# A streaming-encoder block on 8 cores: the past tiles' cumulative log decays from two fp16 products instead of one fp32 product

## The chip, the cores and the metric

The kernel runs as one program on the 8 cores of one Trainium2 chip, without any exchange between them. Each core owns 512 of the 4096 frames (4 tiles of 128). The metric is the device time of the slowest core in microseconds; lower is better.

## The reference

Only the first of the three head groups, the gated linear attention, matters here. Its decays come from a low-rank path of the projection, are summed cumulatively within chunks of 64 frames, and carry a state from chunk to chunk:

```python
log_a = jax.nn.log_sigmoid((g_lr @ w_a2[l] + b_a[l]).astype(jnp.float32)) / GLA_TAU   # GLA_TAU = 16
...
b = jnp.cumsum(la, axis=2)
b_end = b[:, :, -1]
k_dec = k * jnp.exp(b_end[:, :, None] - b)
att = jnp.einsum('bnthk,bnshk->bnhts', q, k_dec)
intra = jnp.einsum('bnhts,bnshv->bnthv', att, v)
u = jnp.einsum('bnshk,bnshv->bnhkv', k_dec, v)
g_end = jnp.exp(b_end)
def step(state, xs):
    g_c, u_c = xs
    return g_c[..., None] * state + u_c, state
...
inter = jnp.einsum('bnthk,nbhkv->bnthv', q * g_end[:, :, None], s_prev)
return (intra + inter).reshape(B, S, H, dv)
```

The other two groups (sliding-window attention, cross-attention into 256 memory rows), the gates, the output projection and the two RMS norms are computed by the same program and are not touched by the change.

## The kernel before

**Two stages.** A core must know the recurrent state at the start of its own 512 frames. It gets it from the frames ahead of them, the "past tiles", of 128 frames each, taken backwards from the nearest: 15 rounds (`NEAR = 15`, i = 0 to 14), and 13 more far ones only if a flag says that some decay has not died out; in the profiled execution they are skipped. Then come the 4 own tiles, with all projections, attention and the output.

**Each engine has a written list.** Nothing is scheduled by a planner. Every engine (TensorE, ScalarE, VectorE, GpSimd, and SyncE for the DMAs) runs its own list in the order in which the code writes it, and semaphores (`past["la"]` and so on) hold an instruction until the other engine has come so far. So what stands ahead of an instruction on its engine delays it too.

**One round i of the past stage**, by engine, with the line numbers of the profile:

- VectorE: `past_low_rank` (L1304, `p_lr`), `past_lrT` (L1311), `past_low` (L1295, low half of x, 128x1024), then up to three blocks of the splitting of the weights into fp16 halves (L1208, L1218), then `past_la`: `la` (L1318), its first row put aside (L1323) and replaced by the running sum of the nearer tiles (L1325). After that a small mean (L1287), in two rounds of three another block of splitting (L1218), then `past_kdec` (L1343, L1345, L1347) and `past_nearer` (L1333).
- TensorE: the state sum of the tile before, `past_sum` (four parts, each three fp16 products of 128x512), with the transposition of `p_lr` (L1983) after the first part and the product `past_z` (`proj<-wa,lrT`) after the second; half of the next tile's projection (`past_project`, fp32, 128x272), then `past_cum`, which is the product that is changed (`proj<-la,after`), then the other half of the projection (`past_project_rest`). The products all go through the helper on L1888.
- ScalarE: `past_key` (L831), one piece of the weights' splitting or of their bounds (L799, L786), `past_log` (L839, L841, L843), `past_square` (L808), another such piece, `past_decay` (L850), `past_high` (L820).

`past_cum` multiplies the 128x128 triangle `after` (1/16 above the diagonal, and in its first row) with `la`; ScalarE takes the exponential of the result, VectorE multiplies the keys with it. The round closes on itself: `past_nearer(i)` gives the row that `past_la(i+1)` puts in. Rounds of i = 1, 4, 7, ... are called phase 1 below, i = 2, 5, 8, ... phase 2, i = 3, 6, 9, 12 phase 0: phase 0 has no splitting block between `la` and `past_kdec`, and a chain of small VectorE instructions for a weight group's scale (L1190 to L1200) after `past_nearer`. Round 14 is followed on TensorE by the first projection of an own tile (`proj<-W,hT_hi`), whose low half `hT_lo` VectorE copies (L1173) right after `past_la(14)`.

The own tiles already sum their decays in the new manner: `la_hi` (L1718), `la_lo` (L1720), and two products with `later16`. Between the past stage's round 0 and round 1, the same two buffers serve as room for the angles of the rotary embedding (L1424 to L1440).

## Time and profile before

| | us |
|---|---|
| median of 3 runs | 419.73 (419.37 to 424.28) |
| the profiled execution, its own time | 419.22 |
| its span, slowest core (core 1) | 417.5 |
| spans of the 8 cores | 415.0 to 417.5 |

The profile is one execution, seen on core 1. Its span is 1.7 us shorter than its time, which lies 0.5 us under the median. The past stage with its preparation takes the first 160 us of the span, the own tiles the rest.

### The profile page before, as it was taken

Reading aid. Unit: us, or ns where it says so; the run is one execution under the profiler, and the core shown is the slowest. Engines: PE = TensorE matmul, PEld = TensorE weight load, DVE = VectorE, ACT = ScalarE, POOL = GpSimd, SP = SyncE. Lnnn points to the kernel's source line nnn. Section 1 sums busy time; section 2 is a strip of 40 time slices with the busy share of each in tenths; the row PEclk is TensorE's granted clock in tenths of the full one; section 3 lists DMA queues with packets and bytes.
Section 4 is the critical chain, followed back from the end, with each engine's and each line's share of the span. In section 5 each row is a group of like instructions: output and inputs, shape, how many; then the busy total and the mean of one; then the engine's idle time right before and its main releaser. Section 6 shows DMA issues by size and latency. Waiting matters only on the chain.

```text
span 417.5 us, 6715 instructions; the slowest of 8 cores (415.0 to 417.5 us)
## 1 busy us (share of the span) xinstructions
PE 386.3 (93%) x2345; PEld 226.0 (54%) x2345; DVE 269.7 (65%) x679; ACT 218.2 (52%) x390; POOL 50.4 (12%) x118
## 2 busy tenths in 40 slices
PE   0997889999999899999999999999999999998993
PEld 0676555565556555476555556455654555455531
DVE  0692367878878789678627825674557478984542
ACT  1167386987778878664166743632243473632110
POOL 4111021121102110010020101110110100012000
PEclk9999999999999999999999999999999999999999
DMA  7999953484768432303022330000058021001102
GB/s 180 303 287 285 328 193 112 142 285 169 225 228 283 171 111 95 104 2 116 36 102 102 102 102 0 2 2 0 2 203 297 6 101 52 2 0 52 50 5 97
DMA packets 12201, 51.52 MB, mean 123 GB/s; under 512 B 1777, under 2 KB 3842, under 8 KB 10114
## 3 DMA queue, kind: packets, MB, share of 16 engines
q1 hardware_dynamic: 12162, 51.03, 37.1%
q8 instruction: 21, 0.34, 0.3%
q14 instruction: 18, 0.15, 0.1%
HBM read 48.92 MB, written 2.10 MB: 122 GB/s over the span
## 4 chain that ended last, share of the span: by engine, by line
PE 73%; DVE 8%; SPq 7%; issue 6%; ACT 2%; DMA 2%; DVEq 0%; POOLq 0%; POOL 0%; ACTq 0%
PE proj L1888 49%; PE score L1888 9%; PE turn L1888 4%; PE decay_ps L1888 3%; SPq L488 3%; DMA small<-core_masks 2%; PE kv_ps L1888 2%; SPq L457 2%; DVE W L1218 1%; PE turn L2274 1%; PE score L2118 1%; PE turn L1897 1%; ACT decay L850 1%; PE turn L2296 1%; DVE decay L1343 1%
## 5 line engine op out<-in xcount | busy, mean ns | idle before, releaser
L1888 PE MATMUL proj<-W,hT_hi 128*128 128x512 f16 (+1 forms) x448 | 125.7, 365 | 0.0
L1888 PE MATMUL proj<-W,hT_lo 128*128 128x512 f16 (+1 forms) x224 | 81.7, 365 | 0.0
L1888 PEld LDWEIGHTS proj<-W,hT_hi 128*128 128x128 f16 x448 | 42.3, 98 | 44.6 <-issue 3.1
L1888 PE MATMUL proj<-w_pk,hT_hi 128*128 128x272 f32 x128 | 34.9, 421 | 10.3 <-DVE w_pk L1389 10.3
L1888 PEld LDWEIGHTS proj<-w_pk,hT_hi 128*128 128x128 f32 x128 | 26.1, 206 | 16.5 <-issue 10.2
L1888 PEld LDWEIGHTS proj<-W,hT_lo 128*128 128x128 f16 x224 | 21.9, 98 | 23.2
L1888 PE MATMUL turn<-w_pk,hT_lo 128*128 128x272 f32 x112 | 28.1, 393 | 0.0
L619 POOL TENSOR_TENSOR small<-small 128x1 f32<-128x1 f32 x15 | 12.7, 847 | 120.4 <-DVE small L1287 120.4
L1888 PE MATMUL proj<-W 128*128 128x512 f16 x120 | 26.6, 379 | 0.0
L1218 DVE SCALAR_TENSOR_TENSOR W<-scratch,small,W 128x512 f16<-128x512 f32 (+1 forms) x40 | 25.8, 684 | 0.0
L1363 DVE SCALAR_TENSOR_TENSOR gates<-tanh_z,proj 128x512 f32<-128x512 f32 (+1 forms) x12 | 7.2, 598 | 25.8 <-ACT tanh_z L877 25.7
L877 ACT ACTIVATE tanh_z<-proj,small 128x512 f32<-128x512 f32 (+1 forms) x12 | 7.4, 616 | 31.1 <-PE proj L1888 30.9
L1888 PEld LDWEIGHTS turn<-w_pk,hT_lo 128*128 128x128 f32 x112 | 21.0, 190 | 4.8 <-issue 0.3
L1888 PE MATMUL score<-W,gqk 128*128 128x512 f16 x84 | 22.3, 380 | 1.0 <-issue 0.8
L808 ACT ACTIVATE tanh_z<-gates 128x1024 f16<-128x1024 f32 x15 | 15.6, 1042 | 11.7 <-DMA gates<-x_past 11.7
L786 ACT ACTIVATE W<-scratch,small 128x1365 f32<-128x1365 f32 (+3 forms) x15 | 19.8, 1318 | 0.5
L799 ACT ACTIVATE W<-scratch,small 128x512 f16<-128x512 f32 (+1 forms) x25 | 15.5, 670 | 6.9 <-DVE small L1196 6.9
L1888 PEld LDWEIGHTS proj<-W 128*128 128x128 f16 x120 | 11.5, 98 | 13.8 <-issue 0.6
L999 ACT ACTIVATE x_hi<-W 128x512 f16<-128x512 f32 x8 | 5.0, 626 | 25.6 <-DVE W L1634 19.9
L1888 PE MATMUL proj<-W,w_pk 128*128 128x512 f32 x40 | 17.9, 597 | 0.0
L1295 DVE SCALAR_TENSOR_TENSOR W<-gates,small,W 128x1024 f16<-128x1024 f32 x14 | 17.7, 1264 | 0.0
L820 ACT ACTIVATE W<-gates,small 128x1024 f16<-128x1024 f32 x14 | 16.0, 1144 | 0.7 <-POOL small L619 0.4
(336 smaller groups left out, 726.0 us busy)
## 6 DMA issues: line engine op xcount, KB each, us to landing
scratch<-w_group SPq DMA_DIRECT2D x4, 2048.0 KB, 11.6
gates<-x_past SPq DMA_DIRECT2D x15, 512.0 KB, 5.6
w_pk<-w_out SPq DMA_DIRECT2D x5, 1024.0 KB, 5.2
hT_hi<-x_past_t SPq DMA_DIRECT2D x8, 512.0 KB, 4.2
W<-w_group SPq DMA_DIRECT2D x2, 2048.0 KB, 14.9
W<-w_out SPq DMA_DIRECT2D x2, 2048.0 KB, 8.7
hT_lo<-x_past_t SPq DMA_DIRECT2D x7, 512.0 KB, 7.5
W<-w_mem SPq DMA_DIRECT2D x2, 1024.0 KB, 16.7
```

The source lines that it names most:

```text
L457: sp.dma_start(x_p[b], x_past[i]).then_inc(x_past_in[b], 16)
L488: sp.dma_start(dst, source).then_inc(memw_in[1], 16)
L619: g.tensor_tensor(p_rs[:, i % 2:i % 2 + 1], p_ms[:, i % 2:i % 2 + 1], minus_half[:, 0:1], ALU.pow)\
L786: a.activation(junk, raw_rooms[RAW[g][0]][:, begin:end], ACT.Abs, scale=g_top, accum_out=w_parts[:, g, part:part + 1]).then_inc(s["w_sum_s ...
L799: a.activation(w_hi(g)[:, k, :], raw(g)[:, k, :], ACT.Copy, scale=block_scale(g, k))\
L808: a.activation(square_junk, x_p[i % 2], ACT.Square, accum_out=p_ss[:, i % 2:i % 2 + 1])\
L820: a.activation(x_split[split_buf(i)][:, 0, :], x_p[i % 2], ACT.Copy, scale=p_rs[:, i % 2:i % 2 + 1])\
L877: a.activation(tanh_z[:, 0:width], ps[:, cols], ACT.Tanh, scale=unscale_half[:, g:g + 1])\
L1218: v.scalar_tensor_tensor(out=w_lo(g)[:, k, :], in0=raw(g)[:, k, :], scalar=block_scale(g, k), in1=w_hi(g)[:, k, :], op0=ALU.mult, op1=ALU. ...
L1295: v.scalar_tensor_tensor(out=buf[:, 1, :], in0=x_p[i % 2], scalar=p_rs[:, i % 2:i % 2 + 1], in1=buf[:, 0, :], op0=ALU.mult, op1=ALU.subtra ...
L1363: v.scalar_tensor_tensor(out=gates[:, n.p, at:at + width], in0=tanh_z[:, 0:width], scalar=1.0, in1=ps[:, cols], op0=ALU.add, op1=ALU.mult) ...
L1888: return t_.matmul(o, lhsT=l, rhs=r, start=first, stop=last)
```

## The change

`la` is split into a high and a low fp16 half, as in the own tiles: two VectorE instructions more in each past tile, after the first row has been replaced, and the fp32 product becomes two fp16 products that add up in the same bank. `after16` is an fp16 copy of `after`, made once by GpSimd. The semaphore `past["la"]` counts five steps for a tile instead of three. Since `la_hi` and `la_lo` are now in use during the past stage, the angles get their room in `k_twice`.

```diff
@@ GpSimd, set-up
             g.memset(after[0:1, :], 1.0 / GLA_TAU).then_inc(s["pads_set"], 1)
+            pool.wait_ge(s["pads_set"], 6)
+            g.tensor_copy(after16[:], after[:]).then_inc(s["pads_set"], 1)
@@ ScalarE, past_log
-                wait(act, q["la"], 3 * i - 2)
+                wait(act, q["la"], LA_STEPS * (i - 1) + 1)
@@ VectorE, past_la
-                dve.wait_ge(q["la"], 3 * i + 1)
+                dve.wait_ge(q["la"], LA_STEPS * i + 1)
                 v.tensor_copy(la_first, la[0:1, :]).then_inc(q["la"], 1)
-                dve.wait_ge(q["la"], 3 * i + 2)
+                dve.wait_ge(q["la"], LA_STEPS * i + 2)
                 v.tensor_copy(la[0:1, :], nearer).then_inc(q["la"], 1)
+                dve.wait_ge(q["la"], LA_STEPS * i + 3)
+                v.tensor_scalar(la_hi[:], la[:], LA_MIN, None, ALU.max).then_inc(q["la"], 1)
+                dve.wait_ge(q["la"], LA_STEPS * i + 4)
+                v.scalar_tensor_tensor(out=la_lo[:], in0=la[:], scalar=LA_MIN, in1=la_hi[:], op0=ALU.max,
+                                       op1=ALU.subtract).then_inc(q["la"], 1)
@@ VectorE, the angles' room
-            turns_f = la_hi[:].bitcast(F32)[:, 0:(TILES + 1) * ROPE_HALF].rearrange("p (t j) -> p t j", j=ROPE_HALF)
-            turns_i = la_lo[:].bitcast(I32)[:, 0:(TILES + 1) * ROPE_HALF].rearrange("p (t j) -> p t j", j=ROPE_HALF)
+            turns = k_twice[:].rearrange("p h a d -> p (h a d)")
+            turns_f = turns[:, 0:(TILES + 1) * ROPE_HALF].rearrange("p (t j) -> p t j", j=ROPE_HALF)
+            turns_i = turns[:, 2 * HD:2 * HD + (TILES + 1) * ROPE_HALF].bitcast(I32).rearrange("p (t j) -> p t j", j=ROPE_HALF)
@@ TensorE, past_cum
-                pe.wait_ge(past["la"], 3 * (i + 1))
-                mm(cum_ps, after[:], la[:], True, True).then_inc(past["sums"], 1)
+                pe.wait_ge(past["la"], LA_STEPS * (i + 1))
+                mm(cum_ps, after16[:], la_hi[:], True, False)
+                mm(cum_ps, after16[:], la_lo[:], False, True).then_inc(past["sums"], 1)
@@ TensorE, start
-            pe.wait_ge(s["pads_set"], 6)
+            pe.wait_ge(s["pads_set"], 7)
```

On VectorE, in a phase-2 round of the changed kernel, this stands in a row (changed kernel; L1322 is `la`, L1291 the mean, L1222 a block of splitting, L1352 the first step of `past_kdec`):

```order
L1322 SCALAR_TENSOR_TENSOR la<-proj,la_e 128x256 [waits past_sums,past_log]
L1327 COPY la_rows<-la 1x256 [waits past_la,past_nearer]
L1329 COPY la<-la_rows 1x256 [waits past_la]
L1331 TENSOR_SCALAR la_hi<-la 128x256 [waits past_la]
L1333 SCALAR_TENSOR_TENSOR la_lo<-la,la_hi 128x256 [waits past_la]
L1291 TENSOR_SCALAR small<-small 128x1 [waits past_rs,past_ss]
L1222 SCALAR_TENSOR_TENSOR W<-scratch,small,W 128x272 [waits w_hi_s]
L1352 TENSOR_TENSOR decay<-gqk,decay 128x256 [waits past_G,past_k,past_dec]
```

L1331 and L1333 are new; the rest stands in the same order as before, behind them.

On TensorE, in the round of an even i, before (the halves of the next projection around `past_cum`):

```order
L1888 MATMUL turn<-w_pk,hT_lo 128x272 x3
L1888 MATMUL proj<-la,after 128x256 [waits past_la]
L1888 MATMUL turn<-w_pk,hT_lo 128x272 x4
L1888 MATMUL score<-W,gqk 128x512 [waits past_xlo,past_kdec]
L1888 MATMUL score<-W,gqk 128x512 x2
```

and now:

```order
L1898 MATMUL turn<-w_pk,hT_lo 128x272 x3
L1898 MATMUL proj<-la_hi,after 128x256 [waits past_la]
L1898 MATMUL proj<-la_lo,after 128x256
L1898 MATMUL turn<-w_pk,hT_lo 128x272 x4
L1898 MATMUL score<-W,gqk 128x512 [waits past_xlo,past_kdec]
L1898 MATMUL score<-W,gqk 128x512 x2
```

The place of the product on TensorE is the same; it is two instructions of fp16 in place of one of fp32, and its wait is for two VectorE steps more.

## Rows read from the trace of the kernel before

**Rows 1.** The page: busy time by engine, and the granted clock in 40 slices.
```profile
PE 386.3 (93%) x2345; PEld 226.0 (54%) x2345; DVE 269.7 (65%) x679; ACT 218.2 (52%) x390; POOL 50.4 (12%) x118
...
PEclk9999999999999999999999999999999999999999
```

**Rows 2.** Busy time by stretch, second stretch the rounds: PE, PEld, DVE, ACT, POOL.
```profile
54.00:160.00 106.00, 101.04 (x443) 61.03 (x441) 84.84 (x223) 84.42 (x152) 16.19 (x32) 1.00 0.58 192
```

**Rows 3.** Tile `la`: who waited for its last step, over the whole run (us, times).
```profile
who waited for it (us, times):
  PEld proj L1888: 5.1, 9
...
  PE proj L1888: 1.4, 2
```

**Rows 4.** Timeline of round 5: start us, us, engine, line, tiles, [idle before <-releaser].
```profile
81.90 2.06 DVE L1218 SCALAR_TENSOR_TENSOR W<-scratch,small,W 128x512 f16<-128x512 f32 x3
...
83.89 0.41 DVE L1318 SCALAR_TENSOR_TENSOR la<-proj,la_e 128x256 f32<-128x256 f32 x1
...
84.72 0.28 DVE L1325 COPY la<-la_rows 1x256 f32<-1x256 f32 x1
84.92 0.13 DVE L1287 TENSOR_SCALAR small<-small 128x1 f32<-128x1 f32 x1
...
85.05 0.70 PE L1888 MATMUL proj<-la,after 128*128 128x256 f32 x2
...
85.59 2.00 PE L1888 MATMUL proj<-w_pk,hT_hi 128*128 128x272 f32 x8
85.79 0.38 ACT L850 ACTIVATE decay<-proj 128x256 f32<-128x256 f32 x1 [0.28 <-PE proj L1888]
86.20 0.43 DVE L1343 TENSOR_TENSOR decay<-gqk,decay 128x256 f32<-128x256 f32 x1 [0.48 <-ACT decay L850]
...
87.47 0.82 PE L1888 MATMUL score<-W,gqk 128*128 128x512 f16 x3
...
87.67 0.21 DVE L1304 TENSOR_SCALAR p_lr<-proj,small 128x16 f32<-128x16 f32 x1
```

**Rows 5.** Timeline of an own tile: the same two VectorE steps, and their two products.
```profile
219.68 0.29 DVE L1718 TENSOR_SCALAR la_hi<-la 128x256 f16<-128x256 f32 x1
...
220.01 0.42 DVE L1720 SCALAR_TENSOR_TENSOR la_lo<-la,la_hi 128x256 f16<-128x256 f32 x1
...
228.04 0.27 PE L1888 MATMUL decay_ps<-la_hi,later 128*128 128x256 f16 x1
228.15 0.27 PE L1888 MATMUL decay_ps<-la_lo,later 128*128 128x256 f16 x1
228.26 0.17 PE L1888 MATMUL kv_ps<-halves,la_hi 128*128 128x2 f16 x1
```

**Rows 6.** Timeline of rounds 2 and 12, two of the six with a cover.
```profile
60.35 0.28 DVE L1325 COPY la<-la_rows 1x256 f32<-1x256 f32 x1
...
61.19 0.59 PE L1888 MATMUL proj<-la,after 128*128 128x256 f32 x2
...
61.62 2.00 PE L1888 MATMUL turn<-w_pk,hT_lo 128*128 128x272 f32 x8
...
61.82 0.38 ACT L850 ACTIVATE decay<-proj 128x256 f32<-128x256 f32 x1
...
143.22 0.28 DVE L1325 COPY la<-la_rows 1x256 f32<-1x256 f32 x1
...
144.42 0.38 ACT L850 ACTIVATE decay<-proj 128x256 f32<-128x256 f32 x1 [0.43 <-PE proj L1888]
```

**Rows 7.** Timeline of round 14 and the first own projection.
```profile
159.29 0.67 DVE L1173 COPY hT_lo<-turn 128x1024 f16<-128x1024 f16 x1
...
160.11 0.39 PE L1888 MATMUL proj<-W,hT_hi 128*128 128x272 f16 x2
```

**Rows 8.** Timeline of the start: GpSimd's last set-up step, TensorE's first product, the DMA wait.
```profile
5.36 0.20 POOL L590 MEMSET after<- 1x128 f32 x1
...
10.26 5.33 PE L1888 MATMUL proj<-w_pk,hT_hi 128*128 128x272 f32 x11 [10.26 <-DVE w_pk L1389]
...
38.18 2.18 PE L1888 MATMUL score<-W 128*128 128x256 f32 x9 [1.75 <-DMA small<-core_masks]
```

More of the change, by code:

```diff
@@ L175, in build_kernel @@
         after = sb("after", [P, P])
+        after16 = sb("after16", [P, P], F16)
         la_rows = sb("la_rows", [1, 2, GLA_KW])
@@ L410, in build_kernel @@
         G_SUM, G_OUT, GT_PS, STATE_PS, STATE_IN = 1, 5, 9, 10, 11
+        LA_STEPS = 5
         proj_ps = [sem(f"proj_ps{g}") for g in range(NG)]
@@ L1331, in past_nearer @@
                 dve.wait_ge(q["dec"], i + 1)
-                dve.wait_ge(q["la"], 3 * i + 3)
+                dve.wait_ge(q["la"], LA_STEPS * i + 3)
                 v.scalar_tensor_tensor(out=nearer, in0=cum_ps[0:1, :], scalar=GLA_TAU, in1=la_first, op0=ALU.mult,
@@ L1987, in past_z @@
                 pe.wait_ge(q["lrT"], i + 1)
-                wait(pe, q["la"], 3 * i - 2)
+                wait(pe, q["la"], LA_STEPS * (i - 1) + 1)
                 wait(pe, q["dec"], i)
```

## Prediction, made before the changed kernel ran

> **What bounds the kernel now.** I read the page first: TensorE is busy for 386.3 of 417.5 us, at the full clock (2.4 GHz) in every slice [rows 1]. A reader would conclude that only TensorE's work counts, and the change shortens that work. So the next view is the busy time by stretch: in the rounds of the past stage, 54 to 160 us, TensorE is busy 101.0 of 106.0 us, VectorE 84.8 and ScalarE 84.4 [rows 2]. Three engines that are all fairly full, and work that hops between them, mean that the order of the hops may decide, so the third view is who waited for `la`: TensorE's weight load did, 9 times, its matmul twice [rows 3]. Those nine are rounds 1, 5, 6, 7, 8, 10, 11, 13 and 14. The timeline of round 5 shows how such a round closes [rows 4]: VectorE is late with `la` because three blocks of splitting end only at about 83.9; L1325 starts at 84.72 and ends at 85.00; the product starts at 85.05, takes 0.70, ScalarE's exponential starts at 85.79, `past_kdec` at 86.20, TensorE's next state sum at 87.47, VectorE's next `p_lr` at 87.67. Nothing in this chain had been ready earlier than its predecessor by more than 0.3 us. From `p_lr` VectorE goes on without a long stop to the next `la`. So this is a loop through VectorE, and everything put between `la` and the exponential lengthens the round.
>
> **What the two new VectorE steps cost.** The same two instructions with the same shapes stand in the own tiles: 0.29 and 0.42 us, starting 0.33 us apart [rows 5]. Behind L1325, which takes 0.28, `la_lo` is finished at 0.04 + 0.29 + 0.04 + 0.42 = 0.79 us after `la` was finished before. The hops of 0.04 are from the same rows (219.68 + 0.29 = 219.97, next start 220.01). All of it lies ahead of the product in the list, so none of it can be covered by VectorE's own order.
>
> Here a rule of the Trainium skill may be set against the rows. Its page "VectorE: DVE Perf Modes", section "The TRN2 errata", gives a fixed cost of 58 cycles plus one cycle for each element, divided by the speed-up of the mode; as an estimate from that page the two steps would take 186 and 314 cycles, 0.19 and 0.33 us, and the total below would be about 2.5 us smaller. The rows have 0.29 and 0.42; the same section's measured form for a two-input fp32 operation, N + 151 cycles, gives 0.424 us and agrees with the second. The sum goes by the rows.
>
> **What the product gives back.** In fp32, after a wait, it runs 0.70 us to its end, and the next product starts 0.54 us after it [rows 4]; where TensorE doesn't wait, the next product starts 0.43 us after it [rows 6]. The fp16 pair of the own tiles: the second product starts 0.11 us after the first and ends 0.27 later, so the pair ends at 0.38, and the next starts at 0.22 [rows 5]. That pair had its weights loaded ahead; after a wait I allow 0.01 more, 0.39. The pair is thus 0.31 us quicker to its end and takes 0.21 us less of TensorE.
>
> **A tight round** therefore grows by 0.79 - 0.31 = 0.48 us on the path to ScalarE's exponential. On TensorE's path (wait 0.79 longer, 0.21 less work) the second half of the projection is 0.58 us later; in round 5 its last product could be followed at about 87.41, and the state sum started at 87.47 [rows 4], so TensorE arrives 0.52 us late against VectorE's 0.48. I take 0.50. There are 7 such rounds (5, 6, 7, 8, 10, 11, 13), in all of which the exponential starts 1.07 us after L1325 does (84.72 to 85.79 in round 5): 7 x 0.50 = 3.5 us.
>
> **A round with cover.** In rounds 1, 2, 3, 4, 9 and 12 the exponential starts later than that, 1.20 to 1.48 us after L1325 (round 2: 60.35 to 61.82; round 12: 143.22 to 144.42 [rows 6]). In rounds 2, 3, 9 TensorE is still busy with the projection when `la` is ready; in round 1 ScalarE is. The new distance is 1.07 + 0.48 = 1.55 us, so these rounds grow by what is missing: in the order given 0.07, 0.08, 0.16, 0.35, 0.09 and 0.35, together 1.1 us. The cover is used up in all six.
>
> **Round 14.** Behind `past_la(14)` VectorE copies `hT_lo` (159.29 to 159.96), and the first own projection starts at 160.11 [rows 7]. Start to start, L1325 to the next unheld instruction takes 0.20 us (84.72 to 84.92 [rows 4]) and would take 0.32 + 0.33 + 0.35 = 1.00, so this copy, and with it the own projection, is 0.8 us late. Nothing is given back here, since the projection waits for the copy and not for the sum.
>
> **What costs nothing.** Round 0: VectorE's later work there ends in the memory tiles' products, which wait until 38.18 for a DMA [rows 8]; ahead of it VectorE and ScalarE have 0.2 to 0.5 us to spare after the shift, by a chain of small steps that I followed in the timeline. If that cover is gone, up to 0.6 us come on top. The GpSimd copy of `after`: its set-up ends at 5.56, TensorE starts at 10.26 for want of weights [rows 8], a 128x128 copy more can't be seen. The moved room of the angles changes no order. In the rounds, the mean and the splitting block behind `la` shift by 0.79 too, but VectorE stands idle for 0.48 us ahead of `past_kdec` [rows 4], and that itself moves by 0.48: 0.2 us of cover stays. After round 14 TensorE runs its list with hardly a stop, and all that it waits for starts after the rounds, so a delay at 160 us is a delay at the end.
>
> **Sum.** 3.5 + 1.1 + 0.8 = 5.4 us, on the execution's own time of 419.2: 424.6 us. The median of the runs is 0.5 higher than this execution; the forecast stays on the execution. In per cent it is +1.3, which is within the 2% (8.4 us) that the measurement of this kernel can tell from no change.
>
> **Rivals.**
>
> (a) *TensorE decides.* By the page it is the full engine (93%), and 14 products x 0.21 us are saved: 419.2 - 3.0 = 416.2 us. For it speaks TensorE's 101 of 106 us in the rounds [rows 2]. Against it: in seven of the rounds the product waits for `la` already [rows 3], and the other six have covers of 0.4 us or less. It needs VectorE's 0.79 us to vanish. A gain above 2% would have to find 8.4 us where only 3 can be saved.
>
> (b) *The steps are cheaper than in the own tiles or partly covered*, by a margin I haven't seen: with 0.59 us in place of 0.79, a tight round grows by 0.28 to 0.3, the covered ones by 0.3 in sum, round 14 by 0.6: 2.0 + 0.3 + 0.6 = 2.9 us, 422.1 us. This is also what the cited formula of the Trainium skill would give.
>
> (c) *The pair gives nothing back* and the loop pays for each step in full. Mechanism: after a wait for VectorE, the fp16 pair with its weight load gets to its end no sooner than the fp32 product, because most of that time is a fixed latency. Then a tight round costs 0.79 (5.5 us), the covered ones 0.31 more each (1.1 + 1.9 = 3.0), round 14 0.8: 9.3 us, 428.5 us, over the 2%. With the covers absent as well, 14 x 0.79 = 11.1 us, 430.3 us. It decides from 8.4 us on, 0.60 us a round. Against it: 0.27 us for one product in the own tiles [rows 5] where the fp32 one shows 0.70 after its wait.
>
> (d) *The change doesn't do what it says*, for instance the far rounds come to be run because the flag falls otherwise with rounded halves. The time would jump by tens of us. No row bears on it; I take the flag as unchanged and give this 1%.
>
> **How the numbers follow.** Chances: the forecast with its own spread (423 to 426.5) 68%, (b) and less 12%, (a) 7%, (c) or more 12%, (d) 1%. The unknown sizes are the pair after a wait (0.31 back, or as little as 0.1: +2.6 us), the covers, and round 0 (up to 0.6). A range from 421.8 to 428.0 takes in (b) and most of the way to (c) and leaves out (a) and the far part of (c). Faster by over 2%: 1%. Slower by over 2%: 11%, which is (c) and (d) nearly whole. Within 2%: 88%.
>
> **What the profile of the changed kernel would show.** Right: the product's start waits for `la_lo` in at least 12 of the rounds 1 to 14; from L1325's successor's start to the exponential's start 1.5 to 1.6 us in nearly every round; VectorE +0.71 us of busy time a round; TensorE's busy time lower by some 0.2 us a round and its idle time higher; the first own projection at about 165.5 us in place of 160.1; the stretch from there to the end unchanged within 0.5 us. Wrong: if the distance from L1325 to the exponential is 1.8 us, the pair gave nothing back (c); if it is unchanged at 1.1, the steps are covered (a); if the own tiles' stretch becomes shorter, something there had been waiting for the past stage's clockwork and I have missed it.

## The result, and the profile after the change

The changed kernel took 430.08 us (429.23 to 430.28 in three comparable runs), the kernel before 420.69 in the runs beside it: ratio 1.0226, 95% interval 1.0169 to 1.0283. So it is slower; whether by more than 2% isn't settled, since the interval reaches to both sides. A fourth run took 452.89 us with a mean clock of 0.88 to 0.94 on cores 0 to 3, and such runs, of any kernel, are left out here and below. The forecast was 424.6 with a range up to 428.0, so the kernel is slower by 9.4 us where 5.4 were forecast, and outside the range. The profiled execution took 429.23 us; its slowest core, 5, has a span of 427.5.

The first view that answers why isn't the page but the span and the granted clock by core (four of eight shown):

```profile
core 1: 423.2 us, clock 0.997
core 2: 421.9 us, clock 0.997
...
core 5: 427.5 us, clock 0.985
core 6: 422.0 us, clock 0.995
```

The three fastest cores, 1, 2 and 6, are 5.7, 5.6 and 5.5 us longer than in the kernel before (417.5, 416.3, 416.5). Their clock is about that of before, 0.995 to 0.997 (0.998 and 0.999). The five other cores have a lower clock (0.985 to 0.993) and are 423.4 to 427.5 us long. The time of the kernel is that of its slowest core. So there are two questions: whether the 5.6 us are made as forecast, and what takes the rest.

**The step's own cost.** Round 5 on core 2, against [rows 4]:

```profile
83.51 0.41 DVE L1322 SCALAR_TENSOR_TENSOR la<-proj,la_e 128x256 f32<-128x256 f32 x1
...
84.33 0.28 DVE L1329 COPY la<-la_rows 1x256 f32<-1x256 f32 x1
84.65 0.29 DVE L1331 TENSOR_SCALAR la_hi<-la 128x256 f16<-128x256 f32 x1
...
84.97 0.43 DVE L1333 SCALAR_TENSOR_TENSOR la_lo<-la,la_hi 128x256 f16<-128x256 f32 x1
...
85.46 0.28 PE L1898 MATMUL proj<-la_hi,after 128*128 128x256 f16 x1 [0.87 <-DVE la_lo L1333]
...
85.58 0.27 PE L1898 MATMUL proj<-la_lo,after 128*128 128x256 f16 x1
...
85.89 0.38 ACT L854 ACTIVATE decay<-proj 128x256 f32<-128x256 f32 x1 [0.76 <-PE proj L1898]
```

From L1329 (L1325 before) at 84.33 to ScalarE's exponential at 85.89 are 1.56 us; before they were 1.07, and 1.55 was forecast. `la_lo` ends at 85.40, the first product of the pair starts 0.06 later and the second ends at 85.85, 0.39 after the first one's start. The column of idle time shows that the pair waits for L1333 (0.87 us). The same tile's view over the whole run, against [rows 3], core 5:

```profile
who waited for it (us, times):
  PEld proj L1898: 15.2, 13
  ACT decay L854: 11.9, 13
  PE proj L1898: 9.7, 11
```

TensorE's weight loads had waited for `la` 9 times, 5.1 us in all; for `la_lo` they wait 13 times, 15.2 us. The exponentials of rounds 1 and 14 lie 105.9 us apart before (cores 1 and 2), and 111.5 us now on cores 2 and 6. Round by round, core 2 against core 1 of before, rounds 2 to 14 grow by 0.11, 0.20, 0.71, 0.50, 0.49, 0.48, 0.49, 0.09, 0.49, 0.48, 0.66, 0.48 and 0.47 us. The forecast was 0.08, 0.16, 0.35, 0.50 four times, 0.09, 0.50, 0.50, 0.35, 0.50 and, in round 14, 0.48 on the exponential. Only rounds 4 and 12 miss, by 0.36 and 0.31. The first own projection starts at 164.65, 111.82 us behind the exponential of round 1; before it was 105.86 (54.25 to 160.11 [rows 7]). From it to the end are 257.3 us on core 2 and were 257.4 before.

**Round 4 and round 12.** On core 2, VectorE in round 4, and ScalarE and GpSimd in round 12:

```profile
74.73 0.40 DVE L1322 SCALAR_TENSOR_TENSOR la<-proj,la_e 128x256 f32<-128x256 f32 x1
...
75.59 0.28 DVE L1327 COPY la_rows<-la 1x256 f32<-1x256 f32 x1 [0.46 <-DVE la L1322]
```

```profile
137.80 0.99 POOL L623 TENSOR_TENSOR small<-small 128x1 f32<-128x1 f32 x1 [7.17 <-DVE small L1291]
...
138.87 1.15 ACT L824 ACTIVATE W<-gates,small 128x1024 f16<-128x1024 f32 x1 [0.34 <-POOL small L623]
...
142.09 0.28 PE L1993 MATMUL turn<-ident,p_lr 128*16 128x128 f32 x1 [1.45 <-DVE p_lr L1308]
```

In round 4 the copy L1327 starts 0.46 us after `la` is there, and nothing in the profile holds it; elsewhere this hop is 0.1. The gap is the same on all cores and wasn't there before. In round 12 ScalarE's scaling waits 0.34 us for GpSimd's scale, which the mean (L1291, behind the two new steps) releases 0.8 us later than before (1.22 us after the start of the row copy L1329, where it was 0.42). ScalarE goes on from there to `x_hi`, VectorE waits for `x_hi` before `p_lr`, and TensorE for `p_lr` 1.45 us, where it was 1.14. The prediction had named these 0.79 us of delay and taken them as covered by VectorE's idle time; it had not looked at ScalarE's.

**The rest: TensorE's clock.** The page's clock row, against that of [rows 1]; each digit is a slice of 10.7 us:

```profile
PEclk9998989999999989999999999999999999999998
```

Four slices have an 8 where the kernel before has a 9: those from 32, 53 and 150 us on, and the last, which is the fall behind the program's last work that every core of either kernel shows. The same core in windows of 4 us, and core 2 beside it (the number behind the x of POOL is the granted clock):

```profile
core 2: us, PE busy (x) PEld busy (x) DVE busy (x) ACT busy (x) POOL busy (x), PEclk, DMA share, GB/s
38.00:42.00 4.00, 4.00 (x21) 3.51 (x20) 0.00 (x0) 1.75 (x4) 0.00 (x0) 1.00 0.96 298
56.00:60.00 4.00, 3.96 (x17) 2.32 (x16) 3.79 (x10) 3.57 (x7) 0.00 (x0) 1.00 0.74 247
148.00:152.00 4.00, 3.44 (x16) 1.84 (x15) 3.35 (x13) 2.27 (x5) 0.90 (x2) 1.00 0.00 0
...
core 5: us, PE busy (x) PEld busy (x) DVE busy (x) ACT busy (x) POOL busy (x), PEclk, DMA share, GB/s
38.00:42.00 4.00, 4.00 (x13) 3.25 (x14) 0.00 (x0) 1.98 (x5) 0.00 (x0) 0.65 0.91 275
56.00:60.00 4.00, 4.00 (x12) 2.31 (x11) 1.70 (x5) 2.15 (x5) 0.57 (x2) 0.57 0.05 17
148.00:152.00 4.00, 4.00 (x11) 2.21 (x11) 3.60 (x10) 3.43 (x8) 0.01 (x1) 0.57 0.42 131
```

Cut finer, the clock is 0.50 (1.2 GHz) for 3.4 us at a time, and 1.00 (2.4 GHz) on both sides of it. There are three places: at 36 to 43 us in the products of the memory rows (cores 0, 3, 4, 5), at 53 to 60 in round 1 (the same four), at 144 to 152 in round 12 (cores 0, 5, 7). Cores 1, 2 and 6 have none, and in the profile of before no core has any. What TensorE did just before, on core 5:

```profile
37.91 8.83 PE L1898 MATMUL score<-W 128*128 128x256 f32 x32 [2.55 <-DMA small<-core_masks]
...
55.32 0.28 PE L1898 MATMUL proj<-la_hi,after 128*128 128x256 f16 x1 [2.00 <-DVE la_lo L1333]
...
55.55 3.15 PE L1898 MATMUL proj<-w_pk,hT_hi 128*128 128x272 f32 x8
```

```profile
36.66 7.17 PE L1898 MATMUL score<-W 128*128 128x256 f32 x32 [1.68 <-DVE memT_k L1283]
...
52.63 2.00 PE L1898 MATMUL proj<-w_pk,hT_hi 128*128 128x272 f32 x8
```

Ahead of the second fall it had waited 2.00 us for `la_lo` (1.20 for `la` before), and ahead of the third 0.87 for `la_lo` and 1.45 for `p_lr` (0.08 and 1.14 before): these waits the change has lengthened. Ahead of the first it had waited 2.55 us for the DMA of the masks, and this wait can't be put down to the change. [rows 8] shows 1.75 us for core 1 of the kernel before, but its other cores wait up to 2.45 us there, with no fall behind it:

```profile
35.63 7.17 PE L1888 MATMUL score<-W 128*128 128x256 f32 x32 [2.45 <-DVE memT_k L1279]
```

The wait ends with the masks on some cores and with the memory tiles (`memT_k`) on others, and by core it is 1.26 to 2.45 us in the kernel before and 1.26 to 3.59 in the changed one (two executions of each). What a fall costs is read from the two cores: 32 memory products take 8.83 us in place of 7.17 (+1.66), the exponential of round 2 comes 9.30 us after that of round 1 in place of 7.68 (+1.62; the eight projection products 3.15 in place of 2.00), and that of round 12 comes 10.68 after that of round 11 in place of 9.56 (+1.12). That is 4.4 of the 5.6 us between cores 5 and 2. Another 1.25 are there before the first fall: core 5's masks land later (its products start at 37.91, core 2's at 36.66), which differs between cores in the kernel before too.

### The profile page after: what moved, and what is told of

The parts are those of the page before. It is cut to its first block, busy times and chain, and to the rows that moved or that the text cites. A ratio compares the mean times of both kernels' runs of the same rounds, so it can differ in the third digit from the quotient of the medians.

```text
span 427.5 us, 6746 instructions; the slowest of 8 cores (421.9 to 427.5 us)
## 1 busy us (share of the span) xinstructions
PE 387.5 (91%) x2345; PEld 224.6 (53%) x2345; DVE 280.6 (66%) x709; ACT 219.5 (51%) x390; POOL 49.2 (12%) x119
## 4 chain that ended last, share of the span: by engine, by line
PE 58%; issue 27%; DVE 7%; POOL 3%; DMA 2%; ACT 1%; POOLq 0%; DVEq 0%; SPq 0%; ACTq 0%
PE proj L1898 44%; PE score L1898 5%; POOL small L623 2%; PE decay_ps L1898 2%; DMA w_pk<-w_past 2%; PE kv_ps L1898 1%; PE score L2129 1%; PE turn L2285 1%; PE turn L1907 1%; PE turn L2307 1%; PE turn L1898 1%; ACT W L824 1%; POOL small L633 1%; DVE cos_sin L1437 0%; DVE W L1264 0%
## 5 line engine op out<-in xcount | busy, mean ns | idle before, releaser
L1222 DVE SCALAR_TENSOR_TENSOR W<-scratch,small,W 128x512 f16<-128x512 f32 (+1 forms) x40 | 25.8, 686 | 0.0
L1898 PE MATMUL score<-W 128*128 128x256 f32 x64 | 16.1, 413 | 2.7 <-DMA small<-core_masks 2.5
```

The source lines that it names most:

```text
L1222: v.scalar_tensor_tensor(out=w_lo(g)[:, k, :], in0=raw(g)[:, k, :], scalar=block_scale(g, k), in1=w_hi(g)[:, k, :], op0=ALU.mult, op1=ALU. ...
L1898: return t_.matmul(o, lhsT=l, rhs=r, start=first, stop=last)
```

## The experiments

Theory A: the step's own cost is as forecast, about 5.5 us, and the rest is the falls of TensorE's clock, which follow its long waits. Its rivals are that the pair gives nothing back (the prediction's (c), which has the right size), and that the falls are the chip's doing and not the change's. The kernels of a group ran on one chip, and its runs of the kernel before are given with each.

**1. The two steps with the fp32 product.** VectorE makes `la_hi` and `la_lo`, and nobody reads them in the rounds.

```diff
-                mm(cum_ps, after16[:], la_hi[:], True, False)
-                mm(cum_ps, after16[:], la_lo[:], False, True).then_inc(past["sums"], 1)
+                mm(cum_ps, after[:], la[:], True, True).then_inc(past["sums"], 1)
```

> The changed kernel with its two new VectorE steps (la_hi, la_lo), but the cumulative product again the one fp32 product of la, which waits for all five steps. Nothing is left out. Theory A (the loop through VectorE pays for the steps, the pair gives 0.31 us back, and on top TensorE's clock falls on some cores in the longer waits, about 1.6 us a fall): cores without a fall come to 416.3 + 9.3 = 425 to 426 us, the exponential starts 1.86 us after L1325's successor in every late round, falls on several cores, the time 429 to 433 us. Rival B (the pair gives nothing back and that is the whole 10 us): cores without a fall come out as in the changed kernel, 422 us, time about 430.

Measured: 433.13 us in the one comparable run, beside 421.48 and 420.97 of before. The exponentials of rounds 1 and 14 are 115.1 us apart on core 0, 9.2 more than before and 3.6 more than with the pair. So the pair gives back about what was forecast, and (c) is refuted. Cores without a fall are 424.3 to 426.5 us long. The longest, 430.1 to 431.4, are cores 1, 5 and 6, and these three show falls, each at 56 to 61 us and once before it (at 32 to 44).

**2. The pair without the two steps.** `la_hi` and `la_lo` are constants, so the decays aren't computed from the inputs.

```diff
-        LA_STEPS = 5
+        LA_STEPS = 3
-                v.tensor_scalar(la_hi[:], la[:], LA_MIN, None, ALU.max).then_inc(q["la"], 1)
...
+            g.memset(la_hi[:], -20.0).then_inc(s["pads_set"], 1)
+            g.memset(la_lo[:], 0.0).then_inc(s["pads_set"], 1)
```

> The fp16 pair alone: la_hi and la_lo are constants (-20 and 0) set once at the start, the two VectorE steps are left out, so the cumulative decays are not computed. Theory A: the path from la to the exponential is 0.31 us shorter than before in the seven tight rounds, TensorE has 0.21 us less in the others: 2 to 3 us less than before on every core, 413 to 415 us by core, no fall of the clock in the rounds, time 416 to 418. Rival B: the pair ends no sooner after a wait: time as before, 419 to 420. Rival C (the clock falls since the fp16 pair gives TensorE less to do): falls appear here too and the time is above 419.

Measured: 422.11 us in one comparable run (421.48 and 420.97 of before). The exponentials are 103.6 us apart on core 1, 2.3 less than before, as theory A has it, and that core is 412.8 us long. But cores 4, 5 and 7 show falls between 138 and 147 us, in round 12 (10.68 us from the exponential before it on core 7, 8.99 on core 1), and cores 2 and 5 near 40; core 5, the slowest, is 420.4 long, and the gain is gone. The pair alone, too, leaves TensorE idle for longer: it waits 1.45 us for `p_lr` in round 12, against 1.14 before. In round 1, where TensorE waits 1.21 us as before, no core has a fall. Core 5's fall near 40 us begins in a wait of 4.61 us for the masks and lasts 6.8 us.

**3. TensorE's waits filled.** fp16 products without use (128 x 240, read by nobody) go into its queue where it waits.

```diff
+            def fill(n, i=0):
+                pe.wait_ge(past["k"], i + 1)
+                pe.wait_ge(past["lr"], i + 1)
+                for _ in range(n):
+                    mm((proj[0], turn[1])[i % 2][:, PAST_COLS:512], after16[:], fill_rhs, True, True)
...
+                if 0 < i < NEAR:
+                    fill(12 if i == 1 else 5 if i % 3 else 2, i)
                 pe.wait_ge(past["la"], LA_STEPS * (i + 1))
```

> The changed kernel with idle work on TensorE in its longest waits: 12 fp16 products of 240 columns into unused PSUM columns ahead of the memory values, 12 ahead of the cumulative product of round 1, 5 (phase 0: 2) ahead of it in the other rounds, 5 ahead of the transposition of p_lr in rounds 4, 7, 10, 13. Nothing is left out. Theory A: the falls of the clock go on nearly all cores, the cores without a fall stay at 422 to 423, the slowest core comes down to them, time 424 to 426. If the clock has no part in the 5 us that the prediction missed, the time stays at 429 to 430.

Measured: 427.71 us (ratio 1.0142, 1.0106 to 1.0179). One fall on one core, at 34 to 38 us, ahead of the place of the first filling; the cores are within 421.3 to 425.7 us, and the exponentials 111.8 apart, as in the changed kernel. Work that computes nothing seems to make the kernel faster, though the interval still touches that of the changed kernel; experiments 5 and 6, on one chip, settle it. The two executions that weren't profiled show cores with a clock of 0.992, so the falls became fewer here and didn't end.

**4. The nearer row by a product of its own.** GpSimd splits it, and VectorE's two row copies go.

```diff
+                g.tensor_copy(rows16[0:1, :], nearer).then_inc(q["rows"], 1)
+                g.tensor_tensor(rows16[32:33, :], nearer, rows16[0:1, :], ALU.subtract).then_inc(q["rows"], 1)
...
-                v.tensor_copy(la_first, la[0:1, :]).then_inc(q["la"], 1)
-                v.tensor_copy(la[0:1, :], nearer).then_inc(q["la"], 1)
...
+                    mm(cum_ps, ones16[:], rows16[:], True, False)
+                mm(cum_ps, after16[:], la_hi[:], i == 0, False)
```

> The changed kernel, but the sum of the nearer tiles is no longer put into row 0 of la: GpSimd makes its two fp16 halves off the path and a third fp16 product over 33 rows adds them, issued while VectorE still splits la. The two row copies (0.64 us) leave VectorE's chain. Nothing is left out. Theory A: from the start of la to the last step 1.2 us in place of 1.11 before and 1.9 in the changed kernel, pair 0.31 quicker, so a tight round is 0.1 to 0.2 us shorter than before: cores at 414 to 417 us, no falls in the rounds, time 417 to 420. If the loop through VectorE isn't what sets the rounds, the time stays near 424 or above.

Measured: 423.48 us (ratio 1.0045, 1.0007 to 1.0084): the fastest form of the change, and still not faster than before. The exponentials are 107.3 us apart, 4.3 less than in the changed kernel and 1.4 more than before; a time of 417 to 420 us and no fall in the rounds had been expected. Core 2 shows one in round 12, and core 3 one at 38 us. Round 8 on core 7 shows a part of what was missed:

```profile
102.61 0.39 POOL L658 CAST rows<-la_rows 1x256 f16<-1x256 f32 x1 [1.13 <-DVE la_rows L1351]
...
103.07 0.66 POOL L660 TENSOR_TENSOR rows<-la_rows,rows 1x256 f16<-1x256 f32 x1
...
103.45 1.37 DVE L1312 SCALAR_TENSOR_TENSOR W<-gates,small,W 128x1024 f16<-128x1024 f32 x1
```

GpSimd's two row operations run beside VectorE's, and `x_low` (L1312) takes 1.37 us where it takes 1.26 without them, so 0.1 us a round. Five rounds (4, 7, 10, 12 and 13) are 0.26 to 0.40 us longer than before, for a cause that wasn't followed, and the others up to 0.13 shorter or 0.11 longer.

**5. The changed kernel once more**, unaltered, on another chip, as everything from here on; in this group the kernel before has a median of 420.31.

> The changed kernel once more, unaltered, beside the kernel before on the same chip. Theory A (the step's own cost is +5.5 us, the rest is TensorE's granted clock falling to half for some 3.5 us at a time after its waits for the DMA of the masks, for la_lo in round 1 and in round 12): 428 to 431 us in the runs without disturbance, the cores without a fall of the clock 421 to 424 us long and those with two or three falls 425 to 428; the exponentials of rounds 1 to 14 lie 111 to 112 us apart on a core without falls; the falls are at the same three places, though perhaps on other cores. Theory B (the falls belonged to one execution, and the 430 has another cause): no falls at these places, and the cores still 425 to 428 us long.

Measured: 429.52 us (ratio 1.0241, 1.0187 to 1.0294). Core 1 has no fall, is 422.0 us long, and its exponentials are 111.6 apart. The others have falls at the same three places: five cores at 36 to 44 us, six at 52 to 61, six at 142 to 153. Core 3, one of five with all three:

```profile
38.00:42.00 4.00, 4.00 (x13) 3.23 (x12) 0.00 (x0) 1.19 (x4) 0.00 (x0) 0.63 0.96 292
54.00:58.00 4.00, 4.00 (x12) 2.31 (x11) 1.74 (x6) 2.19 (x5) 0.86 (x2) 0.57 0.14 29
147.00:151.00 4.00, 4.00 (x12) 2.62 (x11) 2.90 (x9) 2.72 (x6) 0.63 (x2) 0.60 0.40 131
```

The slowest, core 2 with 428.6 us, had 0.50 for 7 us at the first place. The waits there are 2.00 to 2.45 us on the five cores with a fall and 1.26 to 1.99 on the three without.

**6. More filling**: 22 products ahead of the memory rows (12), 16 in round 1 (12), 6 and 3 in the other rounds (5 and 2), 9 ahead of four turns of `p_lr` (5).

> The changed kernel with short fp16 products without use (128 x 240, results never read) put in TensorE's queue where it waits: 22 ahead of the memory values (12 in e3_filled), 16 ahead of the pair in round 1 (12), 6 in the other tight rounds (5), 3 in covered ones (2), and 9 ahead of the turn of the low rank in rounds 4, 7, 10 and 13 (5). Nothing else is changed. Theory A: the waits of TensorE where the clock fell are gone, so no core shows a fall between 30 and 160 us, the cores lie within 3 us of each other, and the slowest is 422 to 425 us; time 424 to 426. Where the products are too many, they push the exponential back: the spacing of rounds 1 to 14 then is above 112 us. Theory B (falls don't hang on what TensorE did before): one to five cores show falls as in the changed kernel, 428 to 431.

Measured: 427.2 us (ratio 1.0187, 1.0154 to 1.022), all four runs between 426.55 and 427.48, where the unfilled kernel of experiment 5 took 428.36 to 431.5 on the same chip. In the profiled execution no core shows a fall anywhere between 28 and 228 us, and all eight are within 422.5 to 424.8 us. In the three others, one or two cores have a clock of 0.991 or 0.992 and are 425.1 to 425.7 us long, so falls haven't ended altogether. The expected 424 to 426 was missed for two reasons: the 9 products came in the way (exponentials 112.8 us apart, 1.3 more), and a run takes some 2 us more than its slowest span, which the expectation had left out. What TensorE still waited for in the rounds, core 5 (us in total, times, longest):

```profile
PE turn L1993 <- DVE p_lr L1308: 2.6, 3, 1.4
PE proj L1898 <- DVE la_lo L1333: 2.0, 7, 0.5
```

against 9.7 us in 11 waits for `la_lo`, the longest 2.0, on core 5 of the changed kernel.

**7 and 8. The nearer row by an fp32 product of one row**, without GpSimd; 8 with filling.

```diff
+                    pe.wait_ge(past["la"], LA_STEPS * i + 1)
+                    mm(cum_ps, row_ones[:], nearer, True, False)
                 pe.wait_ge(past["la"], LA_STEPS * (i + 1))
-                mm(cum_ps, after16[:], la_hi[:], True, False)
+                mm(cum_ps, after16[:], la_hi[:], i == 0, False)
```

> Another way to the same sum: the nearer row enters by a product of its own, fp32, one row of weights by 256 columns, ahead of the fp16 pair, so that VectorE's two row copies go and la_hi follows la at once; no work on GpSimd, unlike e4_row_apart. Theory A: VectorE has la, la_hi, la_lo (0.42 + 0.29 + 0.43) in place of la and two copies (0.42 + 0.28 + 0.28), and the pair is 0.35 us shorter than the fp32 product, while the row's product runs beside la_hi and la_lo. A tight round is then 0.2 us shorter than in the kernel before: the exponentials of rounds 1 to 14 lie 103.5 to 105.5 us apart (105.9 before, 107.3 in e4_row_apart), the cores without a fall of the clock are 413 to 416 us, and the slowest, with falls, 417 to 420: time 418 to 422. Theory B (the extra product, which clears nothing before la_lo comes, is in the way by its fp32 passes): spacing 107 to 109 us, 422 to 426.

> The kernel of e7_row_by_fp32_product with products without use as in e6_more_filling (22 ahead of the memory values, 12 ahead of the sum of round 1, 3 in the other tight rounds, 2 in covered ones, 9 ahead of the turn of the low rank in rounds 4, 7, 10 and 13). Theory A: no falls of the clock, all cores 413 to 416 us, time 415 to 418, faster than the kernel before by 1%. Theory B (falls don't hang on TensorE's waits): slowest core as in e7_row_by_fp32_product.

Both missed: 457.21 and 428.19 us. The exponentials are 110.0 us apart in 7, above both theories, and 114.6 in 8, where the filling adds 4.6. Round 8 of kernel 7, TensorE on core 4:

```profile
106.68 2.00 PE L1893 MATMUL turn<-w_pk,hT_lo 128*128 128x272 f32 x8
108.61 0.69 PE L1893 MATMUL proj<-la_rows,row_ones 1*128 1x256 f32 x2
109.24 0.28 PE L1893 MATMUL proj<-la_hi,after 128*128 128x256 f16 x1
```

A product of one row takes no less than one of 128 rows, 0.63 us to the next product's start (0.43 to 0.54 [rows 4, 6]), and with the two copies gone TensorE no longer waited there: `la_lo` was ready at 108.80 and its pair began at 109.24. The other part of kernel 7's time, 29 us over kernel 8's, is something else. Its clock row:

```profile
PEclk9998999999999998888888888888888999999998
```

The granted clock is 0.81 on every core from 184 to 188 us on, for 161 us (on core 4 until 345), in the own tiles, which the edit doesn't touch: 0.19 of 161 us is 30 us. Just before it, every core stands still on TensorE for 2.3 to 3.0 us between two products of an own tile (core 4 from 170.95 to 173.33), with no wait in the profile, and then shows 0.50 for 3.4 to 7 us, from 173.5 us on at the earliest; in the kernel before no such stop is over 1 us there. All four runs took 455.6 to 458.5 us, but in one of them cores 4 and 5 have a clock of 0.989 and 0.985 and are 425.1 and 430.9 us long. Kernel 8, the same with filling, has neither the stop nor the 0.81. Single runs of the kernel before show mean clocks of 0.82 to 0.93 on two or four cores as well, so the edit needn't be the cause. No run here tells what made the stop, or whether the edit had a part in it, and it stays open; the 457.21 us say nothing on the nearer row's product.

**9. Experiment 4 with GpSimd's work later**, beside the long splitting, and with some filling.

```diff
                 pool.wait_ge(q["nearer"], i + 1)
+                if 0 < i < NEAR - 1:
+                    pool.wait_ge(q["lrT"], i + 2)
```

> The kernel of e4_row_apart (the nearer row enters by an fp16 product of its own over its high and low half, which GpSimd makes, and VectorE's two row copies go), with two edits: GpSimd starts on the row only when VectorE has copied lrT of the next round, so that it runs beside the long x low and not beside kdec and what follows; and products without use fill TensorE's waits (22 ahead of the memory values, 12 ahead of the sum of round 1, 3 in the other tight rounds, 2 in covered ones, 4 ahead of the turn of the low rank in rounds 4, 7, 10 and 13). Theory A (GpSimd's work beside VectorE cost e4 its 0.2 to 0.4 us in a tight round, and falls of the clock the rest): exponentials of rounds 1 to 14 103.5 to 105.5 us apart (107.3 in e4_row_apart, 105.9 before), no falls, cores 413 to 416 us, time 416 to 419, faster than the kernel before by 0.5 to 1%. Theory B (the stretch is there wherever GpSimd runs beside VectorE): 106 to 108 us apart, time 419 to 423.

Measured: 425.21 us (ratio 1.0109, 1.0009 to 1.0208; before 420.08), exponentials 110.3 apart, 3.0 more than in 4: nearer to theory B, and above its 106 to 108. Round 8 on core 6:

```profile
106.11 1.31 POOL L660 CAST rows<-la_rows 1x256 f16<-1x256 f32 x1 [2.16 <-DVE lrT L1330]
...
107.10 2.61 DVE L1237 SCALAR_TENSOR_TENSOR W<-W,small 128x512 f16<-128x512 f32 x3
...
107.51 0.99 POOL L662 TENSOR_TENSOR rows<-la_rows,rows 1x256 f16<-1x256 f32 x1
```

Three splitting operations take 2.61 us where they take 2.06 alone [rows 4], and GpSimd's two take 1.31 and 0.99 in place of 0.39 and 0.66. The Trainium skill, "SBUF — State Buffer", section "SBUF: two separate sides", says that VectorE, when it reads two operands from the buffer, and GpSimd lock each other out of a shared pair of ports for a whole instruction. These operations of VectorE read two operands, and the trace agrees in that both sides take longer while they overlap. Cores 3, 5 and 7 show falls at 143 to 150 us, behind a wait for `p_lr` of 1.44.

**10. The mean ahead of the two steps**, and VectorE's instructions moved by eight places.

```diff
+                if 0 < i < NEAR - 1:
+                    past_mean(i + 1)
                 dve.wait_ge(q["la"], LA_STEPS * i + 3)
                 v.tensor_scalar(la_hi[:], la[:], LA_MIN, None, ALU.max).then_inc(q["la"], 1)
...
+            for n in range(8):
+                v.memset(idle_cell[:, n:n + 1], 0.0)
...
-                if not last_near:
-                    past_mean(i + 1)
```

> The changed kernel with the mean of the next round's rows ahead of la_hi and la_lo on VectorE instead of behind them, and eight one-element memsets ahead of round 1 on VectorE, whose only use is to move every later instruction of VectorE by eight places in its stream. Theory A: in round 12 ScalarE's scaling waited for GpSimd's scale (0.34 us), which the mean released 0.66 us later than before the change; that wait goes, and the exponentials of rounds 11 and 12 are 0.2 to 0.35 us closer (9.56 on a core without falls). The 0.46 us between la and its first copy in round 4, which no wait explains, belongs to the place in the stream and goes from there; it may turn up at another instruction. Each tight round is 0.07 longer by the mean. Rounds 1 to 14: 110.9 to 111.6 apart (111.5 in the changed kernel). Theory B: both gaps stay, 112 us apart. The falls of the clock stay in either case: time 428 to 431.

Measured: 426.71 us (ratio 1.0154, 1.0054 to 1.0254; before 420.08). On core 1:

```profile
74.20 0.40 DVE L1323 SCALAR_TENSOR_TENSOR la<-proj,la_e 128x256 f32<-128x256 f32 x1
74.70 0.28 DVE L1328 COPY la_rows<-la 1x256 f32<-1x256 f32 x1
```

```profile
137.53 1.14 ACT L825 ACTIVATE W<-gates,small 128x1024 f16<-128x1024 f32 x1
...
140.75 0.28 PE L1996 MATMUL turn<-ident,p_lr 128*16 128x128 f32 x1 [0.98 <-DVE p_lr L1309]
```

Both misses of the forecast are explained. The gap in round 4 is gone (0.10 between the two). It stands in round 4 on all cores of every kernel here with the changed kernel's VectorE list (after, 1, 3, 5 and 6), and in experiment 12 in round 14, so it hangs on the place in the stream; what is at that place stays open. From round 3 to 4 are 8.81 us in place of 9.17. ScalarE waits no more in round 12, and from round 11 to 12 are 9.10 in place of 9.56; TensorE's wait for `p_lr` is 0.98 in place of 1.45. The exponentials of rounds 1 and 14 are 110.7 us apart. And no core shows a fall in round 12, which hadn't been expected; two show one in round 1, one of them at 37 to 41 us as well. The time expected, 428 to 431, was therefore too high.

**11. The kernel before once more**, profiled on the chip of the experiments from 5 on.

> The kernel before, unaltered, profiled once more. Theory A (the falls belong to the longer waits of the changed kernel): exponentials 105.9 us apart in rounds 1 to 14, no fall of TensorE's clock near 56 or 148 us. A fall near 40 us, ahead of the first of the steps that the change adds to a tight round, would say that this place depends on when the masks land and not on the change alone. Slowest core 416 to 419. Theory B (the falls come by the chip and not by the kernel): three cores or more show falls at all three places, and their spans are 420 to 423 us.

Measured: 418.26 us, all cores 414.2 to 416.5, exponentials 105.9 apart, and no fall on any core at any of the three places, near 40 us neither.

**12. The two steps in round 1 alone**, in the kernel before, with the fp32 product.

```diff
                 dve.wait_ge(q["la"], 3 * i + 2)
+                if i == 1:
+                    v.tensor_scalar(la_hi[:], la[:], LA_MIN, None, ALU.max).then_inc(q["extra"], 1)
+                    dve.wait_ge(q["extra"], 1)
+                    v.scalar_tensor_tensor(out=la_lo[:], in0=la[:], scalar=LA_MIN, in1=la_hi[:], op0=ALU.max,
+                                           op1=ALU.subtract).then_inc(q["extra"], 1)
+                    dve.wait_ge(q["extra"], 2)
```

> The kernel before with the two fp16 steps on VectorE in round 1 alone, ahead of its row copy, and the fp32 product kept everywhere: their results aren't used. One wait of TensorE grows, that of round 1, from 1.2 to some 1.9 us. Theory A (that wait is enough for the clock to fall): some cores show 0.50 for about 3.5 us from 53 to 60 us and none near 144 to 152; a core without a fall is 0.65 us longer than before (415.7 to 417.5), one with it 1.6 us more; time 420.5 to 423. Theory B (the falls of the changed kernel come from something else, such as the fp16 pair doing less work): no fall at 53 to 60 us, time 420 to 421.5.

Measured: 422.21 us (ratio 1.0057, 1.0015 to 1.0098). Cores 1 and 5 show 0.50 at 51 to 57 us, core 7 at 36 to 40, and none has a fall near 144. TensorE on core 1 and on core 2:

```profile
51.40 0.82 PE L1894 MATMUL proj<-la,after 128*128 128x256 f32 x2 [1.99 <-DVE la L1331]
52.01 3.61 PE L1894 MATMUL proj<-w_pk,hT_hi 128*128 128x272 f32 x8
```

```profile
50.95 0.70 PE L1894 MATMUL proj<-la,after 128*128 128x256 f32 x2 [1.99 <-DVE la L1331]
51.48 2.00 PE L1894 MATMUL proj<-w_pk,hT_hi 128*128 128x272 f32 x8
```

Both wait 1.99 us for `la`, which is 0.79 more than before. On core 1 the eight products behind it take 3.61 us, on core 2 2.00. The exponential of round 2 comes 9.09 us after that of round 1 on core 1, and 7.59 on core 2: a fall costs 1.5 us. All later rounds take the same on both cores (98.66 and 98.68 us from round 2 to 14). One longer wait in one round is enough.

Core 7's fall comes ahead of round 1, where this kernel still runs as the kernel before does, behind the same wait as that kernel's core 0 (above), so the first place doesn't need the change:

```profile
36.71 8.67 PE L1894 MATMUL score<-W 128*128 128x256 f32 x32 [2.45 <-DVE memT_k L1279]
```

The counts together, cores with a fall out of those profiled:

| TensorE's wait | falls |
|---|---|
| memory rows, under 2.00 us (all with nothing filled there: before, after, 1, 2, 4, 5, 7, 10, 11, 12) | 0 of 45 |
| memory rows, 2.00 us or more (the same kernels; before and 11 alone: 0 of 4; after and 5: 9 of 10) | 18 of 35 |
| round 1, for `la`, 1.20 us (before, 2, 11) | 0 of 24 |
| round 1, for `la` or `la_lo`, 2.0 us (after, 1, 5, 10, 12) | 17 of 40 |
| round 1, 0.70 us or less (3, 4, 6, 7, 8, 9) | 0 of 48 |
| round 12, for `p_lr`, 1.14 us (before, 1, 11, 12) | 0 of 32 |
| round 12, for `p_lr`, 0.98 to 1.06 us (7, 8, 10) | 0 of 24 |
| round 12, for `p_lr`, 1.44 or 1.45 us, with 0.87 for round 11's sum (after, 5) | 9 of 16 |
| round 12, the same wait, with 0.08 or less for round 11's sum (2, 4) | 4 of 16 |
| round 12, the same wait, 3 products ahead of round 11's sum (9) | 3 of 8 |
| round 12, the same wait, 5 or 6 products there (3, 6) | 0 of 16 |

These are one or two profiled executions of each kernel. The other executions give a mean clock for each core, and in the profiled ones (7 apart) every core without a fall has 0.995 or more and every core with one, but for a single core, 0.994 or less. By this measure, on the chip of the experiments from 5 on, the kernel before has falls too, on 19 of 136 cores; the changed kernel has them on 20 of 32, experiment 12 on 35 of 72, experiment 10 on 17 of 32, 6 on 5 of 32 and 8 on none of 32. So the change doesn't bring the falls in, it makes them several times as frequent, and so does one longer wait alone.

## Why the prediction was wrong

- *What bounds the kernel, the two steps' cost, what the pair gives back*: right. The loop through VectorE decides; L1329 to the exponential is 1.56 us (forecast 1.55); experiment 1 shows the 3.6 us that the pair returns, and experiment 2 the steps' absence. Rival (a) is refuted, rival (b) too: the steps took 0.29 and 0.43 us. (d) shows nowhere, since the stage behind the rounds has its old length. The estimate from the formula of the Trainium skill, "VectorE: DVE Perf Modes", section "The TRN2 errata", 0.19 and 0.33 us, was too low for both steps; the trace doesn't agree with it here.
- *Tight rounds*: 0.47 to 0.50 each, 0.50 forecast. Right.
- *Rounds with cover*: 2, 3 and 9 right within 0.04; 4 and 12 grew by 0.36 and 0.31 more. In 12 the mean's delay reached ScalarE through GpSimd; the part on what costs nothing had checked that delay against VectorE's cover alone. In 4 it is a gap by the place in VectorE's stream. Experiment 10 removed both.
- *Round 14 and the rest*: 0.8 forecast; L1329 to the first own projection is 1.81 us and was 1.03. The own tiles didn't change. Right.
- **The step that failed** is a term that the sum put at nothing: the clock. The prediction read "at the full clock in every slice" from one execution and let it hold for the changed kernel, whose TensorE waits longer. In rounds 1 and 12 those longer waits are followed by falls to 1.2 GHz on some cores, and at the memory rows falls come behind waits of 2 us or more that the kernel before has as well. The sum needed 1.1 to 1.7 us for each fall, and on core 5, the slowest profiled, they come to 4.4 us. That the row showed no fall was luck in part, since other executions of the kernel before have falls.
- *Slowest of eight*: the forecast added the cost to the profiled execution as if every core were alike. The step costs 5.5 to 5.7 us on the cores without falls. In all seven comparable runs of the changed kernel (the first three and those of experiment 5) the slowest core has a mean clock of 0.980 to 0.985, which the profiled cores with three falls have. The falls aren't independent of each other: with the long wait in round 1, 12 of the 13 cores that fell at the memory rows fell in round 1 too, and 5 of the other 27. So the median moved by 9.4 us.
- Rival (c) had the size, at 428.5 to 430.3, by another mechanism. That the number is near is no support for it: experiment 1 excludes it.

What stays open is why one core's clock falls and another's doesn't behind the same wait. The Trainium skill, "TensorE: Matmul & The Clock Gate", section "A second HAM failure mode: psum-queue depth-cycling", tells of a kernel in which frequent short idle times of TensorE between groups of matmuls made the clock swing between its two levels. Round 12 of the changed kernel has two waits in a row, 0.87 and 1.45 us, and 9 of 16 cores fall. But the first of them isn't needed: without it 4 of 16 fall in experiments 2 and 4. Filling ahead of it (3, 6) or a shorter second wait (10) left no fall in round 12 of the profiled executions. The same falls cost more where the work behind them is dense: 1.6 us in the memory products and in round 1, and 1.1 in round 12, where TensorE's wait of 0.39 us for `la_lo` is gone on the cores with a fall.

## What to carry to other kernels

Before work is moved from a full engine to the loop that feeds it, list that engine's longest waits and ask what each becomes; on TensorE a wait that grows can cost more behind its end than in it, and the price is paid by the slowest core. Read the clock by core and in short windows, and look at the spans of all executions: a row of nines is one execution, and other executions of the same kernel had falls. When a delay is called covered, check every engine that the delayed instruction releases, not only its own.

## What the runs showed of the hardware

- TensorE's granted clock fell to half for 3.4 us at a time behind waits of 2.00 us or more at the memory rows (18 of 35 cores; under 2.00 us 0 of 45), of 2.0 us in round 1 (17 of 40; 1.20 us 0 of 24) and of 1.45 us in round 12 (13 of 32 with nothing filled; 1.14 us 0 of 32). A fall cost 1.1 to 1.7 us. Products without use in the waits left none between 28 and 228 us in the profiled executions of experiments 6 and 8; by the mean clocks of all their executions, 5 of 32 cores of 6 still had one, and none of 8.
- An fp32 product with a single row of weights held TensorE for 0.63 us, no less than one of 128 rows (0.54 behind a wait [rows 4], 0.43 without [rows 6]).
- GpSimd's work on a row of 256 elements lengthened VectorE's two-operand operations beside it from 2.06 to 2.61 us for three, and was itself lengthened from 0.39 and 0.66 us to 1.31 and 0.99.
- A granted clock of 0.81, neither of the two levels, held on all eight cores for 161 us in the profiled execution of experiment 7, behind a stop of TensorE of 2.3 to 3.0 us that no wait explains. The kernel took 29 us more than experiment 8, and the cause is open.
- One instruction of VectorE started 0.46 us late at a fixed place in its stream, on all cores, with no wait in the profile (round 4 in five traces with the same list, round 14 in experiment 12); with eight instructions more ahead of it the gap was gone.
